# LayerNorm of three token groups in three sets of banks and buffers, with statistics read out later and the last batch's sample operations moved into the down projection

**Profiler page.** The page is one execution under the profiler, slowest core; times in us unless marked ns, Lnnn a source line. Parts: engine busy times, 40 slices in busy tenths (PEclk is TensorE's granted clock), DMA queues, the critical chain, the costliest instruction groups (busy, mean ns, idle before and its releaser), DMA issues.

```text
span 2837.5 us, 52754 instructions; the slowest of 8 cores (2828.8 to 2837.5 us)
## 1 busy us (share of the span) xinstructions
PE 2729.5 (96%) x18484; PEld 1739.9 (61%) x18484; DVE 1476.1 (52%) x3278; ACT 931.4 (33%) x2005; POOL 496.2 (17%) x755
## 2 busy tenths in 40 slices
PE   7999999999999999999999989999999999999994
PEld 4655666666666666665665556566666666666653
DVE  0375466563555355445616644775535544563546
ACT  1565055330232033113636630643203311330236
POOL 2221063000000000001623102610000000000024
PEclk9999999999999999999999999999999999999997
DMA  9515524434444443443472154344454344434425
GB/s 163 104 31 157 109 49 79 81 77 80 76 74 69 82 75 69 67 89 62 106 192 42 37 157 94 60 75 75 80 88 75 69 68 85 73 61 82 75 46 125
DMA packets 84349, 238.12 MB, mean 84 GB/s; under 512 B 9288, under 2 KB 30032, under 8 KB 83536
## 3 DMA queue, kind: packets, MB, share of 16 engines
q0 software_dynamic: 61136, 190.23, 38.6%
q1 hardware_dynamic: 22944, 44.41, 5.1%
HBM read 405.99 MB, written 21.27 MB: 151 GB/s over the span
## 4 chain that ended last, share of the span: by engine, by line
PE 93%; DVE 2%; ACT 2%; issue 1%; DMA 1%; POOL 1%; DVEq 0%; POOLq 0%; ACTq 0%
PE ps L196 93%; DVE xT L196 1%; DMA X<-xg 1%; ACT xT L196 1%; DVE scr L196 1%; ACT scr L196 0%; POOL xT L196 0%; ACT rstd L196 0%; DMA slab<-w_in 0%; DVE H L196 0%; POOL H L196 0%; DVE rstd L196 0%; ACT ps L196 0%; DVE small L196 0%; DVEq L191 0%
## 5 line engine op out<-in xcount | busy, mean ns | idle before, releaser
L196 PE MATMUL ps<-X,slab 128*128 128x386 bf16 (+3 forms) x10944 | 1681.7, 315 | 21.8 <-DMA slab<-w_in 11.8
L196 PEld LDWEIGHTS ps<-X,slab 128*128 128x128 bf16 x10944 | 1059.4, 97 | 628.1 <-issue 52.2
L196 PE MATMUL ps<-H,slab 128*128 128x384 bf16 (+1 forms) x5760 | 895.5, 314 | 0.0
L196 DVE SCALAR_TENSOR_TENSOR scr<-ps,fcw_s,scr 128x384 f32<-128x384 f32 (+1 forms) x1056 | 616.0, 584 | 410.7 <-ACT scr L196 353.9
L196 PEld LDWEIGHTS ps<-H,slab 128*128 128x128 bf16 x5760 | 561.6, 98 | 307.8 <-issue 7.1
L196 ACT ACTIVATE scr<-ps,fcw_s 128x384 f32<-128x384 f32 (+1 forms) x528 | 291.1, 553 | 1054.9 <-PE ps L196 1054.7
L196 DVE TENSOR_TENSOR xT<-xT,ps 128x384 f32<-128x384 f32 (+1 forms) x549 | 264.5, 521 | 207.8 <-PE ps L196 189.9
L196 POOL DMA_DIRECT2D slab<-w_up x176 | 93.6, 532 | 924.7 <-PE ps L196 924.7
L196 DVE TENSOR_TENSOR H<-scr 128x384 bf16<-128x384 f32 (+3 forms) x278 | 143.4, 518 | 98.1 <-ACT scr L196 69.6
L196 ACT ACTIVATE scr<-xT 128x384 bf16<-128x384 f32 (+1 forms) x192 | 94.5, 496 | 226.0 <-DVE xT L196 181.9
L196 DVE SCALAR_TENSOR_TENSOR xT<-xT,lna_s,ps 128x384 f32<-128x384 f32 x144 | 83.8, 583 | 139.6 <-PE ps L196 139.6
(11 more groups left out here) (111 smaller groups left out, 858.5 us busy)
## 6 DMA issues: line engine op xcount, KB each, us to landing
slab<-w_up POOLq DMA_DIRECT2D x176, 512.0 KB, 6.6
slab<-w_dn POOLq DMA_DIRECT2D x96, 384.0 KB, 5.7
slab<-w_in POOLq DMA_DIRECT2D x56, 512.0 KB, 10.6
slab<-w_o POOLq DMA_DIRECT2D x32, 512.0 KB, 7.5
xT<-xr SPq DMA_DIRECT2D x16, 531.0 KB, 7.4
xT<-spill SPq DMA_DIRECT2D x16, 531.0 KB, 9.1
slab<-w_dl POOLq DMA_DIRECT2D x16, 512.0 KB, 6.6
spill<-xT SPq DMA_DIRECT2D x2, 3072.0 KB
```

The lines of the kernel that those rows point to most:

```text
L196: bi = getattr(engobj, name)(*a_, **k_)
```

**Timings so far.**

- time, median of 3 runs: 2840.01 us (2839.45 to 2842.6)
- the profiled execution: its time, span of its slowest core: 2839.04 us, 2837.5 us
- spans of the 8 cores: 2828.8 to 2837.5 us
- TensorE busy: 2729.5 us, 96%
- VectorE busy: 1476.1 us, 52%
- ScalarE busy: 931.4 us, 33%
- GpSimd busy: 496.2 us, 17%
- mean granted clock, by core: 0.987 to 0.990
- share of the chain that ended last: TensorE 93%, VectorE 2%, ScalarE 2%

**Computes.**

```python
DEPTH = 2; D_MODEL = 2048; D_FF = 5632
def _ln(x, g, b):
    mu = jnp.mean(xf, -1, keepdims=True)
    var = jnp.mean(jnp.square(xf - mu), -1, keepdims=True)
    y = (xf - mu) * lax.rsqrt(var + LN_EPS) * g + b
def _layer(...):
    z = x @ w_in                                   # q, k, v, gates, pooling input
    ...
    mix = jnp.concatenate([a, c, pm], -1) @ w_o    # attention, gated convolution, pooling
    x = _ln(DEEPNORM_ALPHA * x + mix, ln1_g, ln1_b)
    up_ext = jnp.concatenate([ffn_prev, x @ w_up], 1)
    hc = _dwconv3(up_ext, ffn_conv_w)              # causal, width 3
    g, val = jnp.split(hc, 2, -1)
    f = (jax.nn.silu(g) * val) @ w_down
    x = _ln(DEEPNORM_ALPHA * x + f, ln2_g, ln2_b)
```

**Patch.** The three groups get a set of banks and buffers each: means in banks 4, 6, 4, squares in banks 5, 7, 3, so that the ring has three banks while bank 3 is taken; the reciprocal deviation of group 0 lies in a free slot of `H_t` instead of `rstd_t[0]`. The `drain()` of the previous group's norm at each group's second tile goes. The pace of the norm becomes 0.85 and 0.95 steps a tile (it was 1.2 and 0.7), and GpSimd takes two of four multiplications instead of one. The sums of squares trail the tiles by three (it was two); what is left of them follows two ticks into the next group, and the statistics five ticks into it (it was three). In the last group of the program the statistics no longer wait until the norm of group 1 has been added. In the next stage the pace is 1.6 and 1.7 instead of 1.9 and 2.0. The samples' operations of the last FFN batch (`sample_ffn(l, 3)`: ten small VectorE operations, a Silu and two products) are added eight ticks into `dense_ln` instead of ahead of it.

```diff
@@ -879,13 +879,13 @@
                 return H_t[:, slot, :].bitcast(F32)[:, 0:n], Hr(slot, BASE, NT)
 
             def ln_tiles(which, gi, n):
-                return hscr((14 if which == 0 else 6) + gi % 2, n) + (rstd_t[gi % 2][:, 0:n], [("rstd", gi % 2)])
+                return hscr((14 if which == 0 else 6) + gi % 2, n) + (hscr(12 if which == 0 else 0, n) if gi == 0 else (rstd_t[gi % 2][:, 0:n], [("rstd", gi % 2)]))
 
             def ln_stats(l, which, gi, lag, final):
                 lo, hi = GRP[l][gi]
                 n = hi - lo
-                bm = 4 + 2 * (gi % 2)
-                bs = bm + 1
+                bm = (4, 6, 4)[gi]
+                bs = (5, 7, 3)[gi]
                 s1, s1r, rstd, rr = ln_tiles(which, gi, n)
                 while lag:
                     lag.pop(0)()
@@ -954,16 +954,16 @@
             def dense_ln(l, which, keys, ks, evac, final):
                 sls = [SM.get(k) for k in keys]
                 ng = len(GRP[l])
-                ctr["pool"] = (1,)
+                ctr["pool"] = (1, 3)
                 for gi, (lo, hi) in enumerate(GRP[l]):
                     n = hi - lo
-                    bs = 5 + 2 * (gi % 2)
+                    bs = (5, 7, 3)[gi]
+                    if gi == 2:
+                        ctr["ring"] = 3
                     s1, s1r, _, _ = ln_tiles(which, gi, n)
-                    ctr["ratio"] = (0.0, 1.2, 0.7)[gi]
+                    ctr["ratio"] = (0.0, 0.85, 0.95)[gi]
                     lag = []
                     for m in range(16):
-                        if m == 1:
-                            drain()
                         ps, psr = ps_next()
                         mm(ps, psr, sls[m // 4], m % 4, ks, rhsH, lo, hi)
                         if gi == ng - 1 and m % 4 == 3:
@@ -984,16 +984,20 @@
                                 P.add("pool", lambda e: e.tensor_tensor(out=s1, in0=s1, in1=xTap(m, lo, hi), op=ALU.add),
                                       reads=s1r + xTr(m, lo, hi), writes=s1r)
                         lag.append(ssm)
-                        if len(lag) > 2:
+                        if len(lag) > 3:
                             lag.pop(0)()
                         tick()
+                    if gi == ng - 1:
+                        while len(side) > 1:
+                            side_step()
                     if final and gi == ng - 1:
-                        ctr["pool"] = (1, 3)
-                        while side:
-                            side_step()
                         ln_stats(l, which, gi, lag, final)
                     else:
-                        defer(3, lambda gi=gi, lag=lag: ln_stats(l, which, gi, lag, final))
+                        def rest(lag=lag):
+                            while lag:
+                                lag.pop(0)()
+                        defer(2, rest)
+                        defer(5, lambda gi=gi, lag=lag: ln_stats(l, which, gi, lag, final))
 
             def up(l, b, jj, sl, gi):
                 pair = sum(JBS[:b]) + jj
@@ -1100,6 +1104,7 @@
                             side_step()
                     if gi == 2:
                         drain()
+                        ctr["ring"] = 4
                         if l == 1:
                             fence(P, allxT, allov)
                     for i in range(nfirst):
@@ -1244,16 +1249,17 @@
                     jj = ahead
                     if b == 0:
                         sls = [SM.get(("up", l, p)) for p in range(NFIRST)]
-                        ctr["ratio"] = 1.9
+                        ctr["ratio"] = 1.6
                         ctr["pool"] = (0, 1, 3)
                         for gi in range(3):
                             if gi == 1:
                                 while len(side) > 1:
                                     side_step()
-                                ctr["ratio"] = 2.0
+                                ctr["ratio"] = 1.7
                             if gi == 2:
                                 drain()
                                 ctr["ratio"] = 0.0
+                                ctr["ring"] = 4
                             for p in range(NFIRST):
                                 up(l, 0, p, sls[p], gi)
                                 if gi == 2:
@@ -1264,7 +1270,10 @@
                         for gi in range(3):
                             up(l, b, p, sl, gi)
                         SM.release()
-                    sample_ffn(l, b)
+                    if b < 3:
+                        sample_ffn(l, b)
+                    else:
+                        defer(8, lambda: sample_ffn(l, 3))
                     ahead = 0
                     if b < 3:
                         for p in range(2):
```

**Forecast.** The prediction took TensorE to bound the kernel nearly everywhere, except around the four LayerNorms. Its terms, 25 us in the stages + 2 at the end - 2 for banks and GpSimd, gave 25 us and 2815 us, range 2803 to 2829.

**Outcome.** Faster: a run takes 0.71% less time than it did.

The change made the kernel faster: 2820.68 us in the median, 0.9929 of the time before (95% interval 0.9917 to 0.9941), about 20 us less.

A forecast was written before the change was run, and what follows sets the result against it.

The forecast's parts named there:

- Two thirds of 37.5 us come back in the stages: Around the four LayerNorms: of 27.6 us TensorE idle time and 9.9 us lower clock, two thirds return, 25 us.
- The samples' operations meet a VectorE with time to spare: Last FFN batch's operations, 3.5 us, moved eight tiles into dense_ln: most of the first idle stretch goes, twice.
- The norm of group 0 no longer has to end early, thanks to the third set: In the LayerNorm stages: group 0's norm need not end before group 1's statistics; no size of its own.
- VectorE falls below TensorE's time for a tile: In the LayerNorm stages: pace 1.2 to 0.85 steps a tile and GpSimd's half of multiplications should bring this; no separate size.
- At the end the idle time of VectorE is filled, 2 us: During the last statistics, 2809.12 to 2813.69: the remainder of group 1's norm fills VectorE's idle time, winning about 2 us.
- Three matmul banks instead of four, and GpSimd's load, cost 2 us: In the third group: three matmul banks and GpSimd near its limit cost 2 us against the gain.
- the strongest risk, 32 us: Third group and next stage: TensorE waits 0.5 us per evacuation, 64 x 0.5 = 32 us, giving 2847 us; slower: 0.05.

**Why the prediction held, and where its terms were off.**

I had forecast 2815 us, 25 less than before, in a range of 2803 to 2829. Measured are 2820.7, about 20 less. The main cause is the one named: around the four LayerNorms TensorE stood still, since it works in order and came to a matmul over a tile's square, or over GpSimd's sum, before VectorE had done the evacuation that feeds it. Its waits for these two fell from 34.2 to 6.6 us on one and the same core. In the four stages around the LayerNorms its idle time of all kinds fell from 28.1 to 7.8 us there. With the longer trail of squares and the later statistics alone the kernel won 8.5 us, with the samples' operations moved alone 7, and without the new pace and GpSimd's larger share the changed kernel won 0.46% instead of 0.71%, 7 us less. That the time lies so well within the range is partly luck: the stages gave 2.4 us more than their term, the end took 4.3 us where 2 were to be won, and some of the fall came from a stretch that the change does not touch (below).

**Two thirds of 37.5 us come back in the stages.** Right. I had summed 27.6 us of idle time and 9.9 us of a lower clock. The first three stages are 4.8, 8.7 and 5.2 us shorter and the fourth, up to its last square, 8.7: 27.4 us, 73%. On core 2 the sum is 28.0 us, 20.2 of idle time and 7.8 of time in which TensorE is busy with the same work. The clock followed the idle time as expected: 0.96 to 0.98 over the stretches before, 1.00 after over the three that can be compared. How it costs is seen in one place: behind a wait of 3.79 us eight matmuls took 2.77 us instead of 1.46, at a granted clock of 0.50. The 9.9 us for it were a little too many. They are a window's length times the share of the clock that was missing, which also counts half rate while TensorE stands still: the clock was at half rate for 20.5 us of the four stretches and TensorE busy in 16.4 of them, which costs 8.2.

**The samples' operations meet a VectorE with time to spare.** This step failed as I put it. Most of the first idle stretch was to go by the move, but alone it won 7 us, and TensorE's idle time in the stages fell by only 2.4 on core 2. The operations are small but form one block on VectorE, of 3.5 us at the old place and 4.4 at the new one: ten of about 0.2 us each (one of 0.98 at the new place) with gaps between and a Silu on ScalarE. VectorE's mean load says nothing on whether a block fits: what matters is how far TensorE can go on without VectorE. With squares two tiles of 1.46 us behind that is 2.9 us, and TensorE waited 2.0 us at the new place. With three tiles it is 4.4, and the wait is gone; with three tiles and the block at the old place it was 2.5 us. So the move and the longer trail belong together.

**The norm of group 0 no longer has to end early, thanks to the third set.** I had taken this for a part of the gain. With the third set but the old pace the kernel takes 2829.2 us, 0.46% less than before, no better than late statistics and samples' move sum to (0.30% and 0.25%). The third set gave nothing by itself that these runs show. With the old pace the first and third LayerNorm stage even took 117.3 and 118.5 us with it and 115.5 and 116.6 without. I did not run the new pace without it, so it may be what lets the slower pace run over a group's end, or it may be of no use at all.

**VectorE falls below TensorE's time for a tile.** Right as far as the runs go: the changed kernel with the new pace and GpSimd's half of the multiplications is 2.7 to 4.1 us shorter in each of the first three stages than with the old ones. Of this some 1.8 us in the first and third only repay what the third set cost at the old pace. Whether it is the number of steps or GpSimd's half of the multiplications stays open.

**At the end the idle time of VectorE is filled, 2 us.** Wrong in sign: this was the mis-judged term. The step was that the remainder of group 1's norm fills VectorE's idle time during the last statistics. From the last square to the end the changed kernel takes 39.2 us, before 34.9. The last store is issued hardly later after the last square (21.9 us before, 22.5 after), but what follows its issue grows from 13.0 to 17.1 us. Group 1's last store now leaves 2.0 us ahead of group 2's first, where it was 8.2, and the first two stores of group 2 landed after 11.0 us in the median of four cores instead of 6.8. With the pending norm steps again ahead of the last statistics, the last store is issued 1.2 us later after the last square (23.7 us), which is what the filled time is worth. The stretch from the last square to the end is 3.0 us shorter all the same, and on the core looked at the span ends 5.4 us earlier. The time was 2817.2 us, but its interval overlaps that of the changed kernel, and the end of kernels with the same code differs by 2.3 us, so the size is not settled. In part the end would have given something back in any order: with late statistics alone and the old order it took 39.5 us, 25.0 of it up to the last store's issue instead of 21.9. That the statistics of group 1 come later there, and leave more of its norm to the end, is the likely reason, but it was not shown.

**Three matmul banks instead of four, and GpSimd's load, cost 2 us; as the strongest risk, 32 us.** Three banks alone cost nothing measurable (0.9995, 0.9983 to 1.0006). The risk rested on a wait behind every norm step, and no run shows such waits: TensorE's waits for VectorE's convolutions are 0.8 us in all in the kernel with three banks alone and 3.6 us, in four waits, in the changed kernel. Its sum was also wrong as put: 16 tiles and 16 more, four times, are 128 waits and not 64, so 64 us at 0.5 each. GpSimd's load was not tried by itself.

**From stages to the time.** 27.4 us less 4.3 at the end are 23.1, and the time fell by 20. The metric is the slowest of eight cores. The four cores with the first half of a prompt went from 2836.5 to 2811.6 us in the median, 24.9 less. That is more than 23.1 because their stretch with layer 1's attention, which the change does not touch, fell from 300.1 to 297.7 us in these two traces, by chance as far as the runs tell (it is 297.2 to 301.2 in the others). The other four cores went from 2830.9 to 2812.1, so this group is now as long and adds its own scatter. In four runs of the changed kernel the slowest core is 3.5 to 6 us above the median core and is not always the same one (core 4, 2, 0 and 0). In the profiled run it is core 4, which lost 4.5 us to its like in the stretch with layer 1's attention, where its granted clock was 0.91, 0.91 and 0.85 in three windows of 20 us in which core 2 had 1.00 (in a fourth it was 0.98 against core 2's 0.91).

**What to carry to other kernels.**

When an in-order engine consumes what a slower chain feeds, compare the longest block that can stand in the chain with the trail in tiles times the time of a tile; the chain's average load does not tell whether a block will be absorbed (here 52% on VectorE, and a block of 4.4 us against a trail of 2.9). Measure stages between events that both traces have, not in fixed windows, before you divide up a gain. And an end that is made of stores can lose there what it wins ahead of them: here the last store was issued 1.2 us earlier and took 4.5 us longer to the end, so look at the time from the last store's issue to the end each time the order there changes.

**What was not expected of the hardware.**

- The fall of the clock behind a wait did not go by the wait's length alone. At the start of the second stage of core 2, with a wait of 2.49 us, the granted clock over 1330 to 1345 us was 0.89 with late statistics alone and 1.00 with the whole change but the samples' move; with a wait of 3.79 us it was 0.77 before.
- In layer 1's attention stretch a core can take 4 us or more longer at a lower clock in one trace and not in another, with the same code (core 2: 301.8 us before, 297.7 after; core 4 after: 302.2). In the profiled run after, it decided which core was slowest.
- A VectorE multiplication of 128x32 took 0.98 us beside a GpSimd addition, where the same one took about 0.2 us at the old place.
- On core 2, stores of 588 and 768 KB that were issued 2 to 3 us apart landed after 8.6 us in the median (up to 10.3) while earlier ones were still under way. Stores of 588 KB landed after 4.3 and 5.0 us when the last one had left 9 us before.
